# Projection stage reordered between VectorE, ScalarE and GpSimd, and the decode rows placed in attention steps 6 to 10

## The edit

Projections. The running sums go from POOL to DVE (`dve_a_sums`, `dve_a_tail`, behind the rotation on the second and third tile of a block). The copies of the transposed keys and queries go from DVE to ACT (`act_a_keys`, behind ACT's copy of the transposed rows). `dve_a_h` of tile t + 5 stands behind the scaling of tile t, where it was that of t + 4 ahead of the reduction of tile t. The groups `av`, `mean` and `sq` are taken out by DVE one tile later, behind its reduction (`a_kept`). The two `pl` groups go from the third tile of the next block to its first. `sp_a_taps` goes from the end of SP's work on a block's first tile to the start of its second.

Attention. The five pieces `d` go from steps 1 to 5 to steps 6 to 10 (`ROWS_AT`). The decode rows' constants and states are issued behind the store in SP's fourth round. In each round the loads of gates and mixer outputs come ahead of the store, and x has its own function and semaphore (`sp_c_x`, tile qt in round qt, where it was tile qt + 1). Of the first five gathers, one is issued when it was, four each wait for a step (8, 9, 10, 11), the window loads for steps 12 and 13.

```diff
 A_SLOTS = (
-    [(0, 'ag', 0), (0, 'av', 0), (0, 'ag', 1), (0, 'av', 1)],
+    [(-1, 'pl', 0), (-1, 'pl', 1), (0, 'ag', 0), (0, 'av', 0), (0, 'ag', 1), (0, 'av', 1)],
     [(-1, 'rs', 0), (0, 'bi', 0), (0, 'bi', 1), (0, 'zc', 0), (0, 'zc', 1)],
-    [(-1, 'pw', 0), (-1, 'pw', 1), (-1, 'pl', 0), (-1, 'pl', 1), (0, 'cv', 0), (0, 'za', 0), (0, 'za', 1)],
+    [(-1, 'pw', 0), (-1, 'pw', 1), (0, 'cv', 0), (0, 'za', 0), (0, 'za', 1)],
...
+def act_a_keys(e, P, l, t):
+
+    d = P.act_a
+    cols = slice(t * 128, (t + 1) * 128)
+    ps = bfv(P.PS[4])
+    e.wait_ge(P.pe_a.s, P.pe_a.at((l, 'qkt', t)))
+    if t >= 1:
+        e.wait_ge(P.out_q.s, P.out_q.at((l, t - 1)))
+    e.copy(P.QTt, ps[:, 0:512]).then_inc(d.s, d.up((l, 'qt', t)))
+    e.copy(P.KT2[:, :, cols], ps[:, 512:896].rearrange("p (a b) -> p a b", a=3)).then_inc(d.s, d.up())
+    e.copy(P.KA[0:64, 0, cols], ps[0:64, 896:1024]).then_inc(d.s, d.up())
+    e.copy(P.KA[64:128, 1, cols], ps[64:128, 896:1024]).then_inc(d.s, d.up((l, 'ka', t)))
...
         act_a_ht(e, P, l, t + 4)
         if t > 0:
+            act_a_keys(e, P, l, t - 1)
             act_a_square(e, P, l, t + 5)
...
+def a_kept(t):
+
+    return [it for it in a_items(t) if it[1] in ('av', 'mean', 'sq')] if t >= 0 else []
...
-        dve_a_h(e, P, l, t + 4)
         e.wait_ge(P.act_a.s, P.act_a.at((l, 'hsq', t)))
         e.tensor_reduce(P.SS[t % 2], P.SQ.rearrange("p (h d) -> p h d", d=64), AX.X, ALU.add).then_inc(d.s, d.up((l, 'ss', t)))
+        for it in a_kept(t - 1):
+            dve_a_group(e, P, l, it)
         early = [it for it in a_items(t) if it[0] < b]
         for it in early:
             dve_a_group(e, P, l, it)
         dve_a_norm(e, P, l, t)
+        dve_a_h(e, P, l, t + 5)
...
-        if t > 0:
-            dve_a_keys(e, P, l, t - 1)
+        if tt == 1:
+            dve_a_sums(e, P, l, b, 0)
+        elif tt == 2:
+            dve_a_sums(e, P, l, b, 1)
+            dve_a_tail(e, P, l, b)
...
-    for n in range(ROW_ONCE):
-        pool_gather(e, P, l, 0, n)
+    pool_gather(e, P, l, 0, 0)
...
+    for n in range(1, ROW_ONCE):
+        at = ROWS_AT + 1 + n
+        e.wait_ge(P.pe_c2.s, P.pe_c2.at((l, 'sc', at, 'w', 1, at)))
+        pool_gather(e, P, l, 0, n)
...
+ROWS_AT = 6
...
-    if 1 <= qt <= 5:
-        out.append((qt, 'd', qt - 1))
+    if ROWS_AT <= qt < ROWS_AT + 5:
+        out.append((qt, 'd', qt - ROWS_AT))
...
-    sp_sample_state(e, P, l)
+    sp_c_x(e, P, l, 0)
     for qt in range(1, NT + 1):
         sp_c_queries(e, P, l, qt + 2)
+        sp_c_rows(e, P, l, qt + 1)
+        sp_c_x(e, P, l, qt)
         sp_c_store(e, P, l, qt - 1)
-        sp_c_rows(e, P, l, qt + 1)
-        if qt == 8:
+        if qt == ROWS_AT - 2:
+            sp_sample_state(e, P, l)
+        if qt == ROWS_AT + 6:
             sp_sample_rows(e, P, l)
```

More of the change, by code:

```diff
@@ L1250, in dve_a_group, with dve_a_sums, dve_a_tail @@
         e.tensor_scalar(P.TOUT[j], ps[:, 0:256], 0.5 if name == 'tg' else 1.0, None, ALU.mult).then_inc(d.s, d.up((l, 'ev') + it))
+def dve_a_sums(e, P, l, b, c):
+    q = P.dve_a
+    X = P.BIN[:, c, :]
+    SA = P.SA
+    SB = P.SB
+    XW = P.XW[:, c, :]
+    e.wait_ge(P.act_a.s, P.act_a.at((l, 'ev', b, 'bi', c)))
+    e.wait_ge(q.s, q.k)
+    e.tensor_tensor(SA[:, 1:16 + BW], X[:, 1:16 + BW], X[:, 0:15 + BW], ALU.add).then_inc(q.s, q.up())
+    e.wait_ge(q.s, q.k)
+    e.tensor_tensor(SB[:, 3:16 + BW], SA[:, 3:16 + BW], SA[:, 1:14 + BW], ALU.add).then_inc(q.s, q.up())
+    e.wait_ge(q.s, q.k)
+    if c == 1:
+        e.tensor_tensor(SA[:, 7:16 + BW], SB[:, 7:16 + BW], SB[:, 3:12 + BW], ALU.add).then_inc(q.s, q.up())
+        e.wait_ge(q.s, q.k)
+        e.tensor_tensor(SB[:, 15:16 + BW], SA[:, 15:16 + BW], SA[:, 7:8 + BW], ALU.add).then_inc(q.s, q.up())
+        e.wait_ge(q.s, q.k)
+    if b > 0:
+        e.wait_ge(P.pe_a.s, P.pe_a.at((l, 'it', b - 1, 'pl', c)))
+    for hf in range(2):
+        pr = slice(hf * 64, hf * 64 + 64)
+        tot = (SA, SB)[hf]
+        if b == 0:
+            e.tensor_tensor(tot[pr, 16:32], tot[pr, 16:32], P.INVC[pr, c, :], ALU.mult).then_inc(q.s, q.up())
+            e.wait_ge(q.s, q.k)
+        e.tensor_tensor(P.DB[pr, c, :], tot[pr, 16:16 + BW], XW[pr, :], ALU.subtract).then_inc(q.s, q.up((l, 'db', b, c)))
+def dve_a_tail(e, P, l, b):
+    q = P.dve_a
+    e.wait_ge(q.s, q.k)
+    e.tensor_copy(P.BIN[:, :, 1:16], P.BIN[:, :, 1 + BW:16 + BW]).then_inc(q.s, q.up((l, 'tail', b)))
 def dve_a_spread(e, P, l, b):
@@ L1286, in dve_phase_a @@
             dve_a_spread(e, P, l, b - 1)
-        if t > 0:
-            dve_a_keys(e, P, l, t - 1)
+        if tt == 1:
[3 more added lines that the diff above has]
+            dve_a_tail(e, P, l, b)
         for it in a_items(t):
-            if it[1] != 'cv' and it not in early:
+            if it[1] == 's0':
                 dve_a_group(e, P, l, it)
@@ L1293, in dve_phase_a @@
             dve_s0_sums(e, P, l)
-    dve_a_keys(e, P, l, NT - 1)
+    for it in a_kept(NT - 1):
+        dve_a_group(e, P, l, it)
     dve_a_spread(e, P, l, NB - 1)
@@ L2721, in place_signals @@
     P.tap_move = [P.sig('tap_move%d' % i) for i in range(2)]
+    P.c_x = [P.sig('c_x%d' % i) for i in range(2)]
     P.out_x = [P.sig('out_x%d' % i) for i in range(2)]
```

91 lines of the change are left out of this document (30 added, 61 removed).

## The computation

```python
h = rmsnorm(x, w_norm)
a_val, a_gate, z_a, b_in, z_b, q, kv, gate, z_c = split(h @ w_in)
q, k = rope(rmsnorm(q, g_q)), rope(rmsnorm(k, g_k))     # k has three branches
glu = a_val * sigmoid(a_gate)
y_a = silu(layernorm(causal_conv31(glu))) @ w_pw + b_pw
y_b = (mean of the last 2/4/8/16 rows of b_in, minus b_in) @ w_pool * pool_scale
o_c = attention over compressed blocks (32 rows, stride 16)
o_s = attention over the top 8 blocks of 64 rows, chosen by o_c's probabilities
o_w = attention over a window of 256 rows
o = gate0 * o_c + gate1 * o_s + gate2 * o_w
x = x + concat(y_a * silu(z_a), y_b * silu(z_b), o * silu(z_c)) @ w_out
```

## Baseline

| what | value |
|---|---|
| three runs, median (lowest, highest) | 1719.96 us (1714.89, 1735.97) |
| profiled execution, device time | 1713.33 us |
| its span on the slowest core (core 7); all cores | 1711.8 us; 1689.1 to 1711.8 us |
| PE busy | 1297.1 us, 76% of the span |
| DVE, ACT, POOL busy | 837.9, 856.7, 416.4 us |
| chain that ended last | PE 59%, DMA 11%, DVE 11%, issue 8%, ACT 4%, POOL 4% |

### Its profile

How to read it: one execution, slowest core, us unless ns; L and a number is a source line. 1 busy time by engine, 2 the same in 40 slices (tenths; PEclk the granted TensorE clock), 3 DMA queues, 4 the chain that set the end, 5 groups by cost and what they waited for, 6 DMA issues and landing times.

```text
span 1711.8 us, 37086 instructions; the slowest of 8 cores (1689.1 to 1711.8 us)
## 1 busy us (share of the span) xinstructions
PE 1297.1 (76%) x11744; PEld 726.2 (42%) x11744; DVE 837.9 (49%) x2171; ACT 856.7 (50%) x1540; POOL 416.4 (24%) x556
## 2 busy tenths in 40 slices
PE   1779879756879998767157798797668899977775
PEld 0335434423335554555133354444233455545653
DVE  2456765556445542343024676665574554423432
ACT  2345344234658996444024453432346789963442
POOL 7644454412000000102013445535120000011110
PEclk9989899868889999897567998998688999998877
DMA  8936345659463223849934252355584622238484
GB/s 161 171 84 145 97 88 116 116 123 161 114 121 105 76 70 87 135 89 175 168 68 106 67 149 93 103 117 109 118 167 120 146 80 88 70 81 161 74 137 70
DMA packets 140291, 193.63 MB, mean 113 GB/s; under 512 B 49856, under 2 KB 115322, under 8 KB 133290
## 3 DMA queue, kind: packets, MB, share of 16 engines
q0 software_dynamic: 29888, 75.59, 28.0%
q1 hardware_dynamic: 110218, 115.67, 25.0%
HBM read 225.23 MB, written 51.31 MB: 162 GB/s over the span
## 4 chain that ended last, share of the span: by engine, by line
PE 59%; DMA 11%; DVE 11%; issue 8%; ACT 4%; POOL 4%; SPq 3%; DVEq 0%; another core or an unknown queue 0%; ACTq 0%; POOLq 0%
PE ps L783 10%; PE ps L1812 6%; PE ps L1767 6%; PE ps L1781 6%; PE ps L865 6%; DMA arena<-cache_slc,arena 4%; PE ps L2149 4%; PE ps L2130 3%; DMA arena<-qT_d 3%; PE ps L1762 2%; PE ps L1769 2%; PE ps L795 2%; SPq L1668 2%; PE ps L788 1%; DMA y_p<-arena 1%
## 5 line engine op out<-in xcount | busy, mean ns | idle before, releaser
L1859 ACT ACTIVATE arena<-ps 128x512 bf16<-128x512 f32 (+8 forms) x788 | 434.7, 597 | 144.0 <-PE ps L1749 62.9
L1812 PEld LDWEIGHTS ps<-VX,arena 128*128 128x128 bf16 x2896 | 164.4, 98 | 180.7 <-issue 127.9
L1812 PE MATMUL ps<-VX,arena 128*128 128x65 bf16 x2896 | 207.8, 195 | 8.5 <-ACT arena L1859 4.9
L1767 PE MATMUL ps<-arena,KA 128*128 128x512 bf16 x544 | 203.9, 379 | 0.1
L783 PE MATMUL ps<-arena 128*128 128x512 bf16 x896 | 202.1, 384 | 0.0
L865 PE MATMUL ps<-arena 128*128 128x512 bf16 (+2 forms) x768 | 155.0, 359 | 12.5 <-SPq L242 6.2
L1781 PE MATMUL ps<-arena 128*128 128x512 bf16 x512 | 160.2, 386 | 3.8 <-DVE arena L1977 2.4
L783 PEld LDWEIGHTS ps<-arena 128*128 128x128 bf16 x896 | 86.8, 99 | 109.6 <-issue 13.4
L865 PEld LDWEIGHTS ps<-arena 128*128 128x128 bf16 x768 | 75.0, 99 | 87.2 <-issue 20.4
L2066 POOL DMA_INDIRECT KT<-cache_cmp,IDX x4 | 3.8, 960 | 373.7 <-PE ps L1812 356.5
L2130 PE MATMUL ps<-identb,arena 128*128 128x128 bf16 x896 | 71.9, 248 | 29.8 <-ACT arena L2227 17.2
(11 more groups left out here) (368 smaller groups left out, 2319.0 us busy)
## 6 DMA issues: line engine op xcount, KB each, us to landing
stage<-xp SPq DMA_DIRECT2D x16, 512.0 KB, 8.0
arena<-qT_d SPq DMA_DIRECT2D x128, 64.0 KB, 3.6
arena<-xp SPq DMA_DIRECT2D x16, 512.0 KB, 5.6
x<-arena SPq DMA_DIRECT2D x16, 512.0 KB, 2.7
stage<-x SPq DMA_DIRECT2D x16, 512.0 KB, 5.3
arena<-x SPq DMA_DIRECT2D x16, 512.0 KB, 4.7
y_p<-arena SPq DMA_DIRECT2D x16, 512.0 KB, 2.7
win_s<-cache_win SPq DMA_DIRECT2D x32, 255.0 KB, 4.6
```

What stands on the lines that cost most here:

```text
L1767: i = e.matmul(b[:], P.KA[:, g, keys], P.QA[qt % 3][g].rearrange("p a b -> p (a b)"), start=True, stop=mask is None)
L1812: i = e.matmul(bank[:, h4 * 65:(h4 + 1) * 65], pt[:, h4 * 128:(h4 + 1) * 128], P.VX[:, kt, 1 if kind == 'w' else 0, g, :], start=first and ...
L1859: e.activation(P.PT[C_PT[u]][0:rows, :], P.PS[C_BANK[u]][0:rows, :], AF.Exp, scale=0.125).then_inc(a.s, a.up((l, 'exp') + u))
```

## On the chip

The edit saved 4.0% of the run time.

The changed kernel takes **1647.96 us** (median of four runs, 1646.45 to 1651.65) against 1717.74 us (median of four) for the kernel before on the same chip: ratio **0.960, 95% interval 0.957 to 0.963**. The forecast was 1606 us in a range of 1570 to 1650, so the time lies in the range, 2 us from its upper end: of 110.5 us expected only about 70 came.

What follows compares the result with a forecast made beforehand. PE was taken to be held up by waits, for normed rows in the projections and for queries in attention. 1713.3 - 65 (projections) - 45.5 (attention) = 1602.8 us, plus 3 us to the median: 1606 us, range 1570 to 1650.

Steps and rivals of the forecast that it cites:

- (a): Projections: DVE becomes the bound, its sums cost 11.9 us a block, half of the 65 us stays; 1638 us, chance 0.14.
- (b): Projections: PE gets denser but its granted clock stays at 0.95, so 23 us return; 1629 us, chance 0.05.
- (d): Attention: the moved decode rows find no slack on PE, attention gains only 15 us; 1636 us, chance 0.10.
- A block without its waits is 54.4 us, 56 us with the costs: Projections: waits and lower clock, 10.8 us of a 65.15 us block, go; after costs a block gains 9.1 us.
- DVE's new sums, 7.4 us a block: Projections: 6 additions and 4 subtractions a block moved to DVE take 7.4 us, bounds 6.4 and 11.9 us.
- The `pl` groups only change places.: Projections: moving the two `pl` groups to a block's first tile was given no cost of its own.
- The first block, 7.5 us a layer: Projections, first block: 7.5 us of about 13 gained, as its convolution still waits for the decode rows' stores.
- The last block, 7 us: Projections, last block of a layer: no transposes ahead, its stall in the rotated ones goes, 7 us gained.
- rival (e): Both parts: hardly anything changes because hidden waits appear, both gains halve twice; 1680 to 1700 us, chance 0.05.
- Attention, 45.5 us: Attention: query waits 49.1, lower clock 6.4 and pieces `d` 8 us gained, less 18 us of new wait: 45.5 us.
- The new wait at tile 7, 7.4 us: Attention: 24 transfers ahead of tile 7's queries make PE wait 7.4 us, 9.0 us a layer with lower clock.
- (c): Attention: gathers starve the long steps 7 to 15, slower than before, 1846 us at the worst row's stall; chance 0.03.

Runs made afterwards that it cites:

- Experiment 5: Changed kernel with the pooling's running sums and tail back on GpSimd, the rest of the change kept: 1705.59 us, ratio 0.985 to the kernel before.
- experiment 12: On top of experiment 1, DVE scales the rows of tile t+4 at the head of each tile, as before the change: 1655.63 us.
- experiment 1: Changed kernel with GpSimd's scaling of the pooling's weights moved ahead of its other work in the fifth tile: 1629.82 us.
- Experiments 8 and 10: Changed kernel with other repairs and DVE's decode-row rotation behind the third tile's norm, 1621.81 us; with fewer repairs and it before that norm, 1616.03 us.
- experiment 6: Changed kernel with the second to fifth gather all released by step 7 instead of one a step in steps 8 to 11: 1690.96 us.

## Looking back

### Why the prediction was right, and where it was wrong

**Right in sign and in range, and the waits that it set out to remove went**; its 1606 us was 42 us too low. That the time lies in the range is partly luck: it stops 2 us short of the end, which had been set for rivals (a), (b) and (d), and none of them came. Its own sign of being wrong, a block that still takes over 60 us, was met by the second block (65.0 and 64.3 us) and just met by the last (61.1 and 60.8 us). By its own steps:

- *A block without its waits is 54.4 us, 56 us with the costs.* Measured 54.4 us in both layers, but for the third block only: its 10.8 us all came (10.6 us in layer 1), and the costs of 1.0, 0.4 and 0.3 us did not show. The granted clock is 1.00 there, as the step asked, but 0.92 from 137 to 201 us and 0.96 from 256 to 318 us, in the blocks that still wait.
- *DVE's new sums, 7.4 us a block.* 6 x 0.71 + 4 x 0.69 = 7.0 us, near the DVE row, as chosen; with the gaps between them about 7.8 us. *DVE's slow-down by POOL goes*: yes. Experiment 5 shows that the move of the sums carried the gain, and its rows put 4.9 us of a wait of 7.35 us to the slow-down; experiment 12 shows that the third block needed the earlier place of the normed rows as well.
- *"The `pl` groups only change places."* **This is the step that failed.** They moved to a time at which an instruction of POOL that they need, the scaling of the pooling's weights, had not run; it had not been looked at, because nobody waited for it before. PE waited 7.54 us for it and ran slower behind it, in either layer. Two second blocks at 9.1 us were expected and none came; experiment 1 gives 17.2 us of it back.
- *The first block, 7.5 us a layer.* The term was mis-sized: 0.2 and 3.4 us. Old waits for the normed rows made room for new ones, for `av`, for the norm behind the decode rows' rotation, and for ACT. Experiments 8 and 10 show waits behind the decode rows' rotation and their store taking each other's place; no run shows what the block would take without them.
- *The last block, 7 us.* Also mis-sized: 3.7 and 5.4 us. The hidden products now wait for ACT's last key copy, 2.1 us on core 0.
- *ACT's copies, 1.6 us a tile.* Measured 0.59 + 0.48 + 0.26 + 0.26 = 1.6 us. That they would wait for the query store, up to 3.1 us, stood only in rival (e); it cost about 1 us.
- *Attention, 45.5 us.* Measured 39.0 us in the median core. The sum was made from the rows of the slowest core, where the four waits were 49.1 us against 40.0 us on core 0 and 37.1 us in the median of the cores; from that core's 658.2 us to the 614.7 us of the slowest core after, it is 43.5 us.
- *The new wait at tile 7, 7.4 us.* It came at the forecast tile in both layers, at 5.1 us on core 0 (4.4 to 6.3 us on all cores). Its price was put at 18 us for both, and removing it gave 15.8 us.

Of the rivals, (a) and (d) lay nearest in time, 1638 and 1636 us, and neither is what happened: DVE did not become the bound, since even with the key copies it keeps a block of 54.6 us, and the attention gained 39.0 us, not the 15 us of (d). (b), the clock: in the third block PE was busy for 54.12 of 55 us at a granted clock of 1.00. What the Trainium skill ("TensorE: Matmul & The Clock Gate", part 1) says of 1.95 GHz under dense work is not seen in this stretch, as it was not before. (c), the gathers: one a step, no query waited for them in steps 8 to 15. With four released together (experiment 6) 9.07 us appeared, so the mechanism is real, and what kept it off was the spacing, on which the chance of 0.03 rested. The forecast worked out from the Trainium skill ("DMA: Bandwidth & Descriptors", section "Queues, rings and completion order"), where each DMA engine takes turns between queues packet by packet, an estimate of twice 3.6 us for a set of queries beside one gather. Single gathers do not contradict it, as no query was late beside them; with five together the landing of 17.0 us was beyond it.

### What to carry to other kernels

When an instruction is moved to an earlier time, walk back through everything that it waits for, on each engine, and ask where each stands at the new time. A producer that was early enough by accident leaves no trace of waiting, so the profile before cannot show it; the order of the instructions can. And of repairs that look alike in a list of waits, the one at a single place with nothing behind it (weights, states) paid in full, while those in a stretch with several chains in parallel (the first block, ACT's chain) only changed the name of the wait.

### What the runs showed of the hardware

A DVE subtraction over 64 partitions (L1244, 512 columns) takes 0.69 us, as long as an addition over 128 partitions with 525 columns (0.71 us): on these rows the columns count, not the partitions. DVE instructions with two inputs beside POOL's additions take three to five times as long (1.24 us for 0.38 us, 1.33 us for 0.26 us), and the penalty ends with POOL's last one. Behind five gathers of cache rows issued within some 10 us, SP's queue took 14.86 us for four query transfers (2.35 us in the earlier trace rows for an undisturbed set), and one of them landed after 17.0 us, where the median of that stretch is 4.2 us. With one gather a step, some 18 us apart, no query was late.
